# Late keys, three modulation tiles in the front, and value rows added in four column groups

## The diff under test

The second half's key projection, its query and key norm and their transposes move from the front to the lane behind the first gathers (the normed rows lie in `keep` in place of the gather ring). Modulation tile (0, 7) goes from VectorE to TensorE. Tiles (1, 0), (1, 1) and (1, 6) of the second layer, made by TensorE between the gathers before, are made by TensorE in the front. The value rows of a unit are added by four matmuls of 256 columns, each in its own group of 32 PSUM rows, in place of two of 512 columns, and `finish` puts them together by eleven products in place of three.

```diff
-VECTOR_TILES = [(0, i) for i in (4, 5, 6, 7, 8, 9)]
+VECTOR_TILES = [(0, i) for i in (4, 5, 6, 8, 9)]
+GAP_TILES = [(1, 0), (1, 1), (1, 6)]
...
-        tiles = [2 * part + half for part in parts for half in range(2)]
+        tiles = [2 * part + half for part in parts for half in range(2) if (layer, 2 * part + half) not in GAP_TILES + POOL_TILES]
...
-            lane(attention(1) + projection(1) + normed(1, 1), g0 + 1, g0 + 17)
+            late = [("in", 1, 1), ("qknorm", 1), ("qkT", 1, 0), ("qkT", 1, 1)]
+            lane(late + attention(1) + projection(1) + normed(1, 1), g0 + 2, g0 + 18)
...
-    order += [("score", 0, 0), ("mod", 0, 5), ("pool", 0), ("score", 0, 1), next(d), ("in", 0, 1), ("probT", 0, 0), next(d)]
-    order += [("poolout", 0), ("value", 0, 0), ("mod", 0, 6), ("in", 1, 1), next(d), ("probT", 0, 1), next(d)]
-    order += [("value", 0, 1), ("outp", 0, 0), ("mod", 0, 7), ("attout", 0), ("in", 3, 1), next(d), next(d), ("attT", 0)]
-    order += [("mod", 0, 8), next(d), ("outp", 0, 1), next(d), ("mod", 0, 9), ("out", 0, 0), ("qknorm", 1), ("out", 0, 1)]
-    order += [("qkT", 1, 0), ("qkT", 1, 1), ("pool", 1), ("poolout", 1)]
-    order += [("outread", 0, 0), ("outread", 0, 1), ("norm", 0, 1)] + [("mod", *tile) for tile in POOL_TILES[:2]] + normed(0, 1)[1:]
+    order += [("score", 0, 0), ("mod", 0, 5), ("pool", 0), ("score", 0, 1), next(d), ("modpart", 0, 7), ("probT", 0, 0), next(d)]
+    order += [("poolout", 0), ("value", 0, 0), ("outp", 0, 0), ("mod", 0, 6), ("probT", 0, 1), ("mod", 0, 7), next(d)]
+    order += [("value", 0, 1), ("in", 0, 1), ("attout", 0), next(d), ("attT", 0)]
+    order += [("outp", 0, 1), ("mod", 0, 8), next(d), ("in", 3, 1), next(d), ("mod", 0, 9), ("out", 0, 0), ("out", 0, 1)]
+    order += [("outread", 0, 0), ("outread", 0, 1)] + [("modpart", *GAP_TILES[0]), ("pool", 1), ("poolout", 1)]
+    order += [("norm", 0, 1), ("modpart", *GAP_TILES[1])] + normed(0, 1)[1:]
+    order += [("mod", *tile) for tile in POOL_TILES[:2] + GAP_TILES[:2]]
...
-    order += queries(0, [0]) + first[:-1] + [("in", 2, 1)] + queries(0, [1]) + first[-1:]
+    order += queries(0, [0]) + [("modpart", *GAP_TILES[2])] + first[:-1] + [("in", 2, 1), ("mod", *GAP_TILES[2])]
+    order += queries(0, [1]) + first[-1:]
...
-        qk = ring[:, 2, :].rearrange("p (c n) -> p c n", c=CHUNKS)
-        sq = ring[:, 3, 0:1024]
+        qk = (ring[:, 2, 0:1024], keep[:, 6144:7168])
+        sq = (ring[:, 3, 0:1024], keep[:, 7168:8192])
...
-                for half in range(2):
-                    bank = bank_of("acc", v, half)
-                    for s in range(GS):
-                        u = GS * n + s
-                        b = (u + 2 * half) % QUAD
-                        last = nc.tensor.matmul(bank[BLK * b:BLK * b + BLK, :], wt[:, n % 2, s, :],
-                                                ring[:, u % RING, D + half * NT:D + (half + 1) * NT],
...
+                for s in range(GS):
+                    u = GS * n + s
+                    for j in range(QUAD):
+                        bank = bank_of("acc", v, j // 2)
+                        b = (u + j) % QUAD
...
+                        last = nc.tensor.matmul(bank[BLK * b:BLK * b + BLK, j % 2 * QCOLS:(j % 2 + 1) * QCOLS], wt[:, n % 2, s, :],
+                                                ring[:, u % RING, D + j * QCOLS:D + (j + 1) * QCOLS],
...
```

More of the change, by code:

```diff
@@ L34 @@
 QUAD = P // BLK
+QCOLS = D // QUAD
 GS = 1
@@ L61 @@
 COST = {"modpart": 2.2, "dmod": 3.0, "outp": 3.5, "mod": 1.2, "norm": 4.0, "normT": 1.5, "in": 7.0, "out": 7.0, "outread": 1.4, "hrep": 2.0,
-        "query": 3.0, "queryread": 1.0, "keyread": 1.0, "maxes": 1.2, "exps": 1.2, "probTread": 1.0, "attTread": 1.0, "relayread": 0.2, "normscale": 1.0, "normTread": 1.0, "key": 0.6, "score": 1.2, "probT": 1.0, "value": 1.0, "attout": 1.0, "attT": 1.0, "conv": 10.5,
+        "query": 3.0, "queryread": 1.0, "keyread": 1.0, "maxes": 1.2, "exps": 1.2, "probTread": 1.0, "attTread": 1.0, "relayread": 0.2, "normscale": 1.0, "normTread": 1.0, "qknorm": 4.0, "qkT": 1.2, "pool": 1.6, "poolout": 1.2, "key": 0.6, "score": 1.2, "probT": 1.0, "value": 1.0, "attout": 1.0, "attT": 1.0, "conv": 10.5,
         "convread": 2.8, "route": 2.3, "pick": 3.0, "relay": 1.0, "wg": 0.1, "finish": 3.0}
@@ L209, in fills @@
         if name == "modpart":
-            return [(S0 if w[1] // 2 == 5 else T0 if w[0] else 2, stage)]
+            return [(S0 if w[1] // 2 == 5 else 2 if not w[0] or tuple(w) in GAP_TILES else T0, stage)]
         if name == "mod":
-            if tuple(w) in POOL_TILES:
+            if tuple(w) in POOL_TILES + GAP_TILES:
                 return [(3, stage)]
@@ L379, in sums_of @@
             if (layer, i) not in POOL_TILES:
-                return modsum[:, i % 2, :]
+                return modsum[:, summed_tiles.index(("mod", layer, i)) % 2, :]
             return {(1, 2): ring[:, 5, 2 * NT:3 * NT], (1, 3): ring[:, 5, 3 * NT:4 * NT],
@@ L590, in fetch @@
                 elif n == 2:
-                    wait_full(pool, "qkT", 1, 1)
+                    wait_full(pool, "qkT", 0, 1)
                 elif n == 4:
@@ L761, in qkT @@
                     last = nc.tensor.transpose(bank[:, j * P:(j + 1) * P],
-                                               qk[:, c, i * NT + j * P:i * NT + (j + 1) * P], ident[:, :])
+                                               qk[c][:, i * NT + j * P:i * NT + (j + 1) * P], ident[:, :])
                 last.then_inc(full_of("qkT", c, i), 1)
@@ L936, in add_rows @@
                         open_bank("acc", v, half)
-                for half in range(2):
-                    bank = bank_of("acc", v, half)
-                    for s in range(GS):
-                        u = GS * n + s
-                        b = (u + 2 * half) % QUAD
-                        last = nc.tensor.matmul(bank[BLK * b:BLK * b + BLK, :], wt[:, n % 2, s, :],
-                                                ring[:, u % RING, D + half * NT:D + (half + 1) * NT],
[L944 to L949, removed]
+                for s in range(GS):
[3 more added lines that the diff above has]
+                        b = (u + j) % QUAD
+                        other = (b - (j ^ 1)) % QUAD
+                        last = nc.tensor.matmul(bank[BLK * b:BLK * b + BLK, j % 2 * QCOLS:(j % 2 + 1) * QCOLS], wt[:, n % 2, s, :],
+                                                ring[:, u % RING, D + j * QCOLS:D + (j + 1) * QCOLS],
+                                                start=u % UNITS < other,
+                                                stop=u % UNITS >= UNITS - QUAD + other, tile_position=(0, BLK * b))
+                        if closes(n) and s == GS - 1 and j % 2:
+                            last.then_inc(full_of("acc", v, j // 2), 1)
+                if not closes(n):
+                    last.then_inc(summed, 1)
             def gather(v, g):
@@ L979, in modpart @@
                     wait_full(act, *summed_tiles[before])
-                nc.scalar.activation(modsum[:, i % 2, :], bank_of("modpart", layer, i)[:, :], ACT.Copy)\
+                nc.scalar.activation(sums_of(layer, i), bank_of("modpart", layer, i)[:, :], ACT.Copy)\
                     .then_inc(free_of("modpart", layer, i), 1)
@@ L1015, in in_ @@
                 wait_full(act, "in", i, c)
-                dst = (qk[:, c, 0:NT], qk[:, c, NT:2 * NT], vtok[:, c, :], utok[:, c, :])[i]
+                dst = (qk[c][:, 0:NT], qk[c][:, NT:2 * NT], vtok[:, c, :], utok[:, c, :])[i]
                 nc.scalar.activation(dst, bank_of("in", i, c)[:, :], ACT.Copy).then_inc(free_of("in", i, c), 1)
@@ L1191, in dmod @@
                     if k == 0:
-                        last = nc.vector.tensor_scalar(modsum[:, i % 2, :], w[:, q, :], scale, None, ALU.mult)
+                        last = nc.vector.tensor_scalar(sums_of(layer, i), w[:, q, :], scale, None, ALU.mult)
                     else:
-                        last = nc.vector.scalar_tensor_tensor(out=modsum[:, i % 2, :], in0=w[:, q, :], scalar=scale,
-                                                              in1=modsum[:, i % 2, :], op0=ALU.mult, op1=ALU.add)
+                        last = nc.vector.scalar_tensor_tensor(out=sums_of(layer, i), in0=w[:, q, :], scalar=scale,
+                                                              in1=sums_of(layer, i), op0=ALU.mult, op1=ALU.add)
                     if q < 3:
@@ L1234, in qknorm @@
                 wait_read(dve, "in", 1, c)
-                h16 = qk[:, c, :].rearrange("p (h d) -> p h d", d=HD)
-                link(nc.vector.tensor_tensor(sq, qk[:, c, :], qk[:, c, :], ALU.mult))
-                link(nc.vector.tensor_reduce(ssq, sq.rearrange("p (h d) -> p h d", d=HD), axis=AX.X, op=ALU.add))
+                h16 = qk[c].rearrange("p (h d) -> p h d", d=HD)
+                link(nc.vector.tensor_tensor(sq[c], qk[c], qk[c], ALU.mult))
```

(12 more changed lines are left out.)

## What the kernel has to compute

```python
c_act = jax.nn.silu(c)
for layer in range(DEPTH):                       # 2
    mod = c_act @ ada_w[layer] + ada_b[layer]    # 1024 x 6144 weights a layer
    sh1, sc1, g1, sh2, sc2, g2 = ...
    h = rms_norm(x, norm_mix_g[layer]) * (1.0 + sc1) + sh1
    if layer % 2 == 0:
        q, k, v, u = jnp.split(h @ ab_w_in[e], ...)       # 4 x 512 columns
        q, k = rms_norm(q, ...), rms_norm(k, ...)         # per head
        y = concat([dilated_attention(q, k, v), pool(u)]) @ ab_w_out[e]
    else:
        y = short_gated_conv(h, ...)
    x = x + g1 * y
    h = rms_norm(x, norm_ffn_g[layer]) * (1.0 + sc2) + sh2
    x = x + g2 * peer_ffn(h, ...)
# peer_ffn: 8 heads x top 16 experts a token; sum over 128 experts of
#   softmax_gate * gelu(u_tab[e] . h) * v_tab[e],   rows of 1024 float32 each
```

## Baseline

| | before |
|---|---|
| median of 3 | 1671.49 us (1671.42 to 1678.04) |
| the profiled execution, its own time | 1681.86 us |
| its span | 1679.9 us |
| TensorE busy | 1158.4 us (69%) |
| VectorE busy | 1086.1 us (65%) |
| ScalarE busy | 470.7 us (28%) |
| GpSimd busy | 696.4 us (41%) |
| moved by DMA | 667.85 MB, mean 398 GB/s |
| mean granted TensorE clock | 0.777 |

### Profiler output for the unedited kernel

How to read it: one execution, slowest core, us unless ns; L and a number is a source line. 1 busy time by engine, 2 the same in 40 slices (tenths; PEclk the granted TensorE clock), 3 DMA queues, 4 the chain that set the end, 5 groups by cost and what they waited for, 6 DMA issues and landing times.

```text
span 1679.9 us, 19525 instructions
## 1 busy us (share of the span) xinstructions
PE 1158.4 (69%) x6632; PEld 482.7 (29%) x6632; DVE 1086.1 (65%) x2444; ACT 470.7 (28%) x1495; POOL 696.4 (41%) x624
## 2 busy tenths in 40 slices
PE   5986787767675667677656688766676665556665
PEld 2444442223222224343213266322222211101100
DVE  2675566755565585766686664766566777777744
ACT  1312352322232232222233221232233322323221
POOL 0897334533433343334343322334344444444441
PEclk8997778777777777778878789877777767677666
DMA  9965899999999999999999999999999999999995
GB/s 377 353 238 200 324 337 413 421 421 422 420 421 421 421 421 420 421 421 418 421 421 421 420 412 420 418 421 421 419 421 419 413 422 419 416 421 421 421 417 228
DMA packets 94007, 667.85 MB, mean 398 GB/s; under 512 B 10556, under 2 KB 11068, under 8 KB 14036
## 3 DMA queue, kind: packets, MB, share of 16 engines
q0 software_dynamic: 76032, 545.29, 78.7%
q1 hardware_dynamic: 17876, 121.32, 18.1%
HBM read 665.52 MB, written 1.05 MB: 397 GB/s over the span
## 4 chain that ended last, share of the span: by engine, by line
DMA 46%; PE 26%; DVE 16%; issue 5%; ACT 5%; POOL 1%; ACTq 0%; DVEq 0%; SPq 0%; POOLq 0%
DMA t_ring<-in_uv,t_ids 42%; DVE t_ring L1374 6%; PE p_t L887 5%; PE p_a L942 4%; PE p_b L942 3%; PE p_a L869 3%; PE p_b L869 2%; DMA t_wring<-in_ada 2%; PE p_a L753 1%; DMA t_wring<-in_w_conv 1%; DVE t_modsum L1194 1%; ACT t_wt L1132 1%; DMA t_wring<-in_w_out 1%; ACT L1126 1%; PE p_b L850 1%
## 5 line engine op out<-in xcount | busy, mean ns | idle before, releaser
L606 POOL DMA_INDIRECT t_ring<-in_uv,t_ids x512 | 556.3, 1087 | 898.5 <-PE p_a L942 465.7
L1374 DVE CUSTOM_DVE_ANT_0 t_ring<-t_ring,t_hrep 128x1024 f32<-128x1024 f32 x512 | 636.1, 1257 | 424.0 <-DMA t_ring<-in_uv,t_ids 304.0
L942 PE MATMUL p_b<-t_ring,t_wt 128*32 128x512 f32 x1024 | 339.7, 832 | 243.6 <-ACT t_wt L1132 242.1
L942 PE MATMUL p_a<-t_ring,t_wt 128*32 128x512 f32 x1024 | 309.8, 791 | 209.0 <-ACT t_wt L1132 208.1
L1126 ACT ACTIVATE t_gel<-t_dots 128x1 f32<-128x1 f32 x512 | 103.1, 201 | 742.0 <-DVE t_dots L1374 740.8
L1132 ACT ACTIVATE t_wt<-t_wg,t_gel 128x32 f32<-128x32 f32 x512 | 164.5, 321 | 149.3 <-PE p_a L942 73.7
L942 PEld LDWEIGHTS p_b<-t_ring,t_wt 128*32 128x32 f32 x1024 | 42.2, 125 | 484.1 <-ACT t_wt L1132 480.4
L942 PEld LDWEIGHTS p_a<-t_ring,t_wt 128*32 128x32 f32 x1024 | 39.9, 122 | 387.6 <-ACT t_wt L1132 375.0
L887 PE MATMUL p_t<-t_hT,t_wring 128*128 128x128 f32 (+1 forms) x768 | 126.3, 326 | 5.6 <-ACT t_hT L1009 4.3
L887 PEld LDWEIGHTS p_t<-t_hT,t_wring 128*128 128x128 f32 x768 | 113.1, 202 | 34.4 <-issue 22.9
L1126 ACT ACT_TABLE_LOAD x35 | 44.9, 1283 | 52.7 <-DVE t_dots L1374 52.5
(11 more groups left out here) (180 smaller groups left out, 1117.1 us busy)
## 6 DMA issues: line engine op xcount, KB each, us to landing
t_wring<-in_ada SPq DMA_DIRECT2D x40, 1024.0 KB, 9.9
t_wring<-in_w_q SPq DMA_DIRECT2D x24, 1024.0 KB, 10.8
t_wring<-in_w_conv SPq DMA_DIRECT2D x24, 1024.0 KB, 11.1
t_wring<-in_w_out SPq DMA_DIRECT2D x16, 1024.0 KB, 9.8
t_ring<-in_ada POOLq DMA_DIRECT2D x16, 512.0 KB, 5.8
t_ring<-in_uv,t_ids POOLq DMA_INDIRECT x512, 18.4
t_hrep<-in_w_in SPq DMA_DIRECT2D x4, 1024.0 KB, 13.0
t_ring<-in_w_in SPq DMA_DIRECT2D x4, 1024.0 KB, 25.3
```

The lines of the kernel that those rows point to most:

```text
L606: nc.gpsimd.indirect_dma_start(out=ring[:, u % RING, :], out_offset=None, in_=a[f"uv{v // CHUNKS}"], in_offset=bass.IndirectOffsetOnAxis(a ...
L942: last = nc.tensor.matmul(bank[BLK * b:BLK * b + BLK, :], wt[:, n % 2, s, :], ring[:, u % RING, D + half * NT:D + (half + 1) * NT], start= ...
L1374: last = nc.vector.tensor_tensor_reduce(out=ring[:, u % RING, 0:D], in0=ring[:, u % RING, 0:D], in1=hrep[:, v % CHUNKS, u % QUAD, :], scal ...
```

## Timing with the edit

Run time went up by 0.55%.

The changed kernel is slower: 1682.91 us (median of 6 executions, 1680.32 to 1689.24) against 1672.99 us of the kernel before on the same chip (6 executions, 1671.42 to 1678.76). The ratio is 1.0055, 95% interval 1.0031 to 1.0079, so about 9 us more.

What follows compares the result with a forecast made beforehand. DMA engines were taken to bound the kernel from the first retrieved rows on, dependences the front. Terms: 1671.5 - 14.9 (moved loads) + 1 (finish) = 1657.6 us, front zero; predicted 1657.5 us, between 1648 and 1667.

Steps and rivals of the forecast that it cites:

- Which part bounds the kernel: From the first retrieved rows to the end: DMA engines bind at about 421 GB/s, every wait elsewhere hidden behind them.
- bytes moved into the gap come off it: Second-layer tile loads, 6.3 MB, leave the saturated stretch for the front's idle DMA time (140 to 180 us), saving 14.9 us.
- The key work moved behind the first gathers fits in the ring's lead: Behind the first gathers: the second half's moved key work fits in the gather ring's lead, with no cost added.
- The front should end about where it does: Up to the first retrieval near 176 us: 8 us less, 8 us more, so zero change.
- given back behind it: Behind the first output projection: column modulations about 3 us, third new tile 3.6 us and its 1.5 us, 8 in sum.
- the 14.9 us of the moved loads: Saturated stretch: 6.3 MB of modulation weight loads removed at 421 GB/s, all 14.9 us counted as saved.
- Column groups: expected to do nothing but lengthen the last `finish` by 1 us: Every unit: shorter TensorE share frees slots sooner, but DMA is full; last finish, eleven products for three, costs 1 us.
- The strongest way to the slow side: Weight-load waits before the first query and late keys starving early gathers cost some 20 us, 1677 us; slower by over 0.5%: 0.04.
- the sum: Whole kernel: 1671.5 - 14.9 + 1 = 1657.6 us, with the front's change set to zero.

## Looking back

### Why the prediction was wrong

The main cause of the slowdown is that the key work of the second half (projection, norm, transposes) was moved behind the first gathers. In the changed kernel 25.8 us of full DMA bandwidth were lost between 180 and 290 us, in the kernel before 9.9; with the keys put back into the front and all else kept the loss was 10.2 us and the time went from a ratio of 1.0055 to 0.9984 of the kernel before. With the keys in the front while the attention stayed where the change had put it, the loss was 10.4 us and the ratio 0.9990. The column groups have a smaller part: with them alone undone the ratio was 1.0014.

By which way the late keys cost this is shown in part. TensorE, VectorE and ScalarE each go through one fixed order, so every late stage stands in front of dot products and additions of value rows, and only the additions free ring slots: in the changed kernel VectorE made no dot product from 209.7 to 220.2 us, 4.0 us of it waiting for the late projection and 6.5 in the late norm. But a part of the ring's lead, the 22 us of gathers that nine slots hold, was gone before any late stage ran (the late projection begins at 204.4 us). In the three traces with late keys TensorE paused among the replicas of the first tokens, and the first addition came 18.7 to 20.9 us after the first gather; in the six traces with the keys in the front it came after 13.6 to 14.6. That later start takes 5 to 7 us of the lead. Why the pauses go with the late keys is open, and since they went whenever the keys went, no run tells the two parts apart.

- **Which part bounds the kernel, and that bytes moved into the gap come off it: right only from 290 us on.** There the kernels run at about 421 GB/s. But the DMA engines were said to be the bound from the first retrieved rows on, with every wait hidden behind them, and the kernel before moved only 337 GB/s in its slice of 210 to 252 us: among the first gathers it was bound by waits for ring slots. As to the bytes, the first 180 us lost 44 to 48 us of bandwidth in the six traces with the three tiles in front, 54 to 60 in the three without.
- **"The key work moved behind the first gathers fits in the ring's lead": the step that failed.** No sum stood behind it; nine slots of about 2.46 us (the spacing of the last dot products) are 22 us, and the key projection had been priced at 6.9 us. But the lead is there only if it is not already in use. At this place it is: the kernel before has waits of up to 9.5 us for a free slot among its first gathers and already loses 9.9 us there, where the attention of the second half shares the stretch. The late stages take 8.6 + 2.2 us of TensorE in the changed kernel and 6.5 us of VectorE, the first addition comes 5 to 7 us later, and together the added loss was 11.5 us without the column groups (21.1 against 9.6) and 15.6 with them (25.8 against 10.2). The Trainium skill, "PSUM — Partial Sum Buffer", section "Engine vs sequencer instructions", calls the queues of ScalarE, VectorE and GpSimd strict FIFO and says that matmuls start and complete in program order; the trace agrees, the addition behind the 8.6 us projection and the 3.7 us query product began 12.9 us after the one ahead of them, and without a wait of its own.
- **"The front should end about where it does": a size was off.** The first output projection was to come 8 us earlier, and 8 us were to be given back behind it. In three traces of the old front it starts at 134.3, 131.7 and 125.7 us, in the three traces of the new front with late keys at 122.2, 122.4 and 126.3: 7 us earlier on average. From there to the first gather it was 43.3 us on average and is now 53.8: 10.5 us given back, of which I had 8. The first gather is thus 3.6 us later (means 173.8 and 177.4), and of the 14.9 us of the moved loads 11.8 arrive (loss up to 180 us, means 57.3 and 45.5).
- **The late keys as a trade.** They bring the first gather forward by 2.4 us (means 177.4 and 179.9) and cost 14 us of bandwidth behind it (means 24.3 and 10.1 us between 180 and 290 us), the pauses included. That exchange was not weighed at all: the saving in the front was counted, the cost behind it set to zero.
- **Column groups: expected to do nothing but lengthen the last `finish` by 1 us.** The `finish` costs 1.9 us. On the kernel before they cost nothing more that can be told apart (ratio 1.0015, interval 0.9992 to 1.0039), though they halve an addition (1.08 us for 1.92 at the lower clock). With late keys they cost more: without them the changed kernel has 1.0014, with them 1.0055, and the loss of bandwidth goes from 21.1 to 25.8 us. Why the two together cost more is open; in the stretch of 240 to 270 us TensorE was granted 0.50, its lower level of 1.2 GHz, throughout with them, and 0.59 on average without, which would lengthen each attention stage; and the pauses of TensorE were 4.8 us with them and 3.2 without. No run here separates these.
- **The strongest way to the slow side was named half.** It had late keys starving the early gathers, and took 4 chances in 100 for all ways to slower; the part about weight loads in the three-slot ring ahead of the first query is at most the 2.5 us by which the stretch from the output projection to the first gather came out longer than the 8 us expected.

What does not close: by the traces the kernel with only the tiles moved loses 11.5 us less up to 290 us (55.7 against an average of 67.2 in three traces of the old front), and its times are only 0.22% (3.7 us) better. Both profiled executions of the kernel before were 5 to 9 us above the medians of its executions, and that of the kernel with only the tiles moved was the fastest of its 10, so traces of single executions overstate this difference. How much of the 14.9 us arrives in the median is therefore open between 4 and 12. Either way it is less than the sum took off, which had the 14.9 us whole.

### What to carry to other kernels

Before work is moved behind the start of a saturated stretch, look for waits of the transfers on free buffers in that very place: if there are some, the lead is spent, and work put into the in-order queues there has to be priced and not set to nothing. Look also at how long after the first transfer the first buffer comes free: here that moved by 5 to 7 us before any of the added work ran. Moving work off a front is worth what the end of the front moves, and here 2.4 us were bought with 14. Where executions of one kernel differ by 7 us in the stage in question, trace it twice before a sum of such terms is built on it.

### What the runs showed of the hardware that was not expected

The four column groups cut TensorE's busy time from about 1158 to 1000 us, and in all five traces with them the mean granted clock is 0.69 to 0.70, where the four without have 0.78 to 0.79. In 1400 to 1600 us it is 0.73 in the kernel before and 0.53 in the changed one. The DMA engines ran at 419 GB/s in that stretch in both, so the lower clock cost nothing there. The Trainium skill, "TensorE: Matmul & The Clock Gate", "Part 3: Packing small matmuls — row/col tiling", says that several matmuls in separate tiles of the array run at once; the trace agrees for four groups of 32 columns in float32: four matmuls of 256 columns (eight records) take 1.08 us together, two of 512 (four records), which already lay in two groups, 1.92, both at the lower clock, so the same 1,024 columns pass in little more than half the time.

In the three kernels with late keys and the new front TensorE paused twice, for one to three us, while the replicas of the first tokens were made, at the time when the first gathers were under way (2.15 and 2.68 us, marked as issue, in the changed kernel). In the six other traces no pause there is longer than 0.3 us. With the pauses the first dot product, which needs the replicas, came 11.9 to 12.6 us after the first gather, without them 6.8 to 7.5. The column groups are not the cause, as the pauses stay without them; what the cause is stays open.
